# Order of work in front of two Strassen feed-forward layers: weight load, weight sums and snapshots moved

## The edit

The load of the first group's weights of `f01` moves out of `load_fast` to behind the load of `pw2`'s slot 3 (ahead of slots 4 to 7). In both fronts the weight sums, the low parts of A, B, C (of A, B before the second layer) and the addition of the squares move between VectorE's sums of x and its low parts; before the first layer `pw2`'s own low weights move there too. The gate snapshot of the first group moves ahead of the high part of the last block, the up snapshot right behind it.

```diff
+        def load_pair(sp, s, c, j):
...
+            if g == 0:
+                sp.wait_ge(h_split, conv_h0 + M)
+                sp.wait_ge(c_out, 64)
+            else:
+                sp.wait_ge(*free_pair[g, "A"])
+            sp.dma_start(place["A"].raw[:, :, :], gate[:, col:col + P].rearrange("(k p) m -> p k m", p=P)
+                         ).then_inc(p_gate_in[b], 16)
...
         def load_fast(sp, s):
...
                 for j in range(FC):
...
+                    if s.g0 + FC * c + j:
+                        load_pair(sp, s, c, j)
...
+        def gate_snapshot(act, s, g):
+            wait(act, p_prod, g - 1)
+            snapshot(act, s, g, ta, 0, 3, 1)
+
+        def up_snapshot(act, s, g):
+            wait(act, p_hlow, g - 1)
+            snapshot(act, s, g, tb, 1, 1, 2)
+
         def act_fast(act, s):
...
-                    wait(act, p_prod, g - 1)
-                    snapshot(g, ta, 0, 3, 1)
+                    if c or j:
+                        gate_snapshot(act, s, g)
                     if j:
                         silu(g - 1)
-                    wait(act, p_hlow, g - 1)
-                    snapshot(g, tb, 1, 1, 2)
+                    if c or j:
+                        up_snapshot(act, s, g)
...
-                    elif c == 0 or s is f01:
+                    elif c == 0:
                         for name in ("AB", "CD")[u - M + 2]:
+                            act_pair_high(act, g + 1, name)
+                    elif s is f01 and u == M - 1:
+                        for name in "CD":
                             act_pair_high(act, g + 1, name)
                     if c == 1:
                         m = s.order[c][u]
                         if s is f01:
                             act_x_square(act, 1, u, m, s.second.u0 + u + 1)
+                            if u == M - 1:
+                                gate_snapshot(act, f10, g + 1)
                             act_combo_high(act, s.q + 1, m % KH, m // KH)
+                            if u == M - 1:
+                                up_snapshot(act, f10, g + 1)
+                            if u == M - 3:
+                                for name in "AB":
+                                    act_pair_high(act, g + 1, name)
...
@@ dve_fast @@
-                    elif c == 0 or s is f01:
+                    elif c == 1:
+                        if s is f01 and u == M - 1:
+                            for name in "CD":
+                                dve_pair_low(dve, g + 1, name)
+                    else:
...
                             dve_combo_sums(dve, s.q + 1, m % KH, m // KH, s.second.u0 + u + 1)
+                            dve_add_square(dve, 1, u)
+                            if u == M - 3:
+                                dve_pair_sums(dve, g + 1, (0, 1))
+                            elif u == M - 2:
+                                dve_pair_sums(dve, g + 1, (2,))
+                                dve_pair_low(dve, g + 1, "B")
+                                dve_pair_sums(dve, g + 1, (3,))
                             dve_combo_low(dve, s.q + 1, m % KH, m // KH)
-                            dve_add_square(dve, 1, u)
+                            if u == M - 2:
+                                dve_pair_low(dve, g + 1, "A")
@@ sync @@
                 if j >= 5 and j % 2 and (j - 5) // 2 < M:
                     shift_copies((j - 5) // 2)
+                if j == 2 * M + RING - 1:
+                    load_pair(sp, f01, 0, 0)
@@ scalar, in front of the first Strassen layer @@
                 if m + AHEAD < M:
                     high(act, pw2.s0 + m + AHEAD)
-                elif m == M - AHEAD:
+                act_x_square(act, 0, m, m, pw2.u0 + m + 1)
+                if m == M - 1:
+                    gate_snapshot(act, f01, 0)
+                act_combo_high(act, f01.q, m % KH, m // KH)
+                if m == 2:
                     act_pair_high(act, 0, "A")
                     act_pair_high(act, 0, "B")
-                elif m == M - AHEAD + 1:
+                elif m == 4:
                     act_pair_high(act, 0, "C")
-                act_x_square(act, 0, m, m, pw2.u0 + m + 1)
-                act_combo_high(act, f01.q, m % KH, m // KH)
+                elif m == M - 1:
+                    up_snapshot(act, f01, 0)
@@ vector, in front of the first Strassen layer @@
             for m in range(M):
-                if m + AHEAD < M:
-                    low(dve, pw2.s0 + m + AHEAD)
-                elif m == M - AHEAD:
-                    dve_pair_sums(dve, 0, (0, 1, 2))
-                    dve_pair_low(dve, 0, "B")
-                    dve_pair_sums(dve, 0, (3,))
-                elif m == M - AHEAD + 1:
-                    dve_pair_low(dve, 0, "A")
-                    dve_pair_low(dve, 0, "C")
                 dve.wait_ge(w_done, pw2.s0 + m + 1)
...
                 dve_combo_sums(dve, f01.q, m % KH, m // KH, pw2.u0 + m + 1)
+                if m + AHEAD < M:
+                    low(dve, pw2.s0 + m + AHEAD)
+                dve_add_square(dve, 0, m)
+                if m == 2:
+                    dve_pair_sums(dve, 0, (0, 1))
+                elif m == 3:
+                    dve_pair_sums(dve, 0, (2,))
+                    dve_pair_low(dve, 0, "B")
+                    dve_pair_sums(dve, 0, (3,))
+                elif m == 5:
+                    dve_pair_low(dve, 0, "A")
+                elif m == 6:
+                    dve_pair_low(dve, 0, "C")
                 dve_combo_low(dve, f01.q, m % KH, m // KH)
-                dve_add_square(dve, 0, m)
```

More of the change, by code:

```diff
@@ L603, in load_ffn @@
                         load_slot(sp, s.down.s0 + 3 * p + j, i, 12, rows[:, bass.ts(4 * i + p, P)])
+        def load_pair(sp, s, c, j):
+            gate, up = (w[s.layer, s.which] for w in (ffn_w_gate, ffn_w_up))
+            g, col = s.g0 + FC * c + j, (FC * c + j) * P
+            place, b = pair_at(g), (g + 1) % 2
+            if g == 0:
[5 more added lines that the diff above has]
+                         ).then_inc(p_gate_in[b], 16)
+            if g:
+                sp.wait_ge(*free_pair[g, "B"])
+            for name, rows in (("U", up[0:KH * P, col:col + P]), ("B", up[KH * P:, col:col + P])):
+                sp.dma_start(place[name].raw[:, :, :], rows.rearrange("(k p) m -> p k m", p=P)
+                             ).then_inc(p_up_in[b], 16)
         def load_fast(sp, s):
-            gate, up, down = (w[s.layer, s.which] for w in (ffn_w_gate, ffn_w_up, ffn_w_down))
+            down = ffn_w_down[s.layer, s.which]
             for c in range(2):
                 for j in range(FC):
[L609 to L622, removed]
+                    if s.g0 + FC * c + j:
+                        load_pair(sp, s, c, j)
                 for u in range(M):
@@ L940, in act_combo_high, with snapshot @@
                 nc.scalar.activation(xc_hi[:, B11:B21, i, :], xc_raw[:, B11:B21, i, :], ACT.Copy).then_inc(xc_high, 1)
-        def act_fast(act, s):
[L944 to L948, removed]
+        def snapshot(act, s, g, dst, half, source, done):
+            act.wait_ge(p_done, 7 * g + done)
+            bank = source + 4 * group(s, (g - s.g0) // FC, (g - s.g0) % FC)
+            nc.scalar.activation(dst[:, g % 2, half * HALF:(half + 1) * HALF], ps[:, bank, 0:HALF],
+                                 ACT.Copy).then_inc(p_snap, 1)
+        def gate_snapshot(act, s, g):
[4 more added lines that the diff above has]
+            snapshot(act, s, g, tb, 1, 1, 2)
+        def act_fast(act, s):
             def silu(g):
@@ L981, in act_fast @@
                         act_narrow_high(act, s, c, 1, 0)
-                    snapshot(g, ta, 1, 3, 4)
+                    snapshot(act, s, g, ta, 1, 3, 4)
                     if c == 0 and j == 0:
@@ L989, in act_fast @@
                         act_narrow_high(act, s, c, 1, 1)
-                    snapshot(g, tb, 0, 3, 7)
+                    snapshot(act, s, g, tb, 0, 3, 7)
                 silu(g)
```

## The program it belongs to

```python
def swiglu_ffn(h, w_gate, w_up, w_down):
    return (jax.nn.silu(h @ w_gate) * (h @ w_up)) @ w_down

for i in range(DEPTH):
    x = x + 0.5 * swiglu_ffn(rms_norm(x, norm_ffn_pre[i]), ffn_w_gate[i, 0], ffn_w_up[i, 0], ffn_w_down[i, 0])
    h = rms_norm(x, norm_mix[i])
    y = conv_module(h, ...) if i % 2 == 0 else gla_mixer(h, ...)      # conv_module ends in: silu(...) @ w_pw2 + b_pw2
    x = x + y
    x = x + 0.5 * swiglu_ffn(rms_norm(x, norm_ffn_post[i]), ffn_w_gate[i, 1], ffn_w_up[i, 1], ffn_w_down[i, 1])
```

## The kernel as it stood

| | before |
|---|---|
| median of 3 runs | 2068.64 us (2066.43 to 2069.25) |
| profiled execution | 2067.86 us, span 2066.1 us, mean granted clock 0.993 |
| TensorE matmul (PE) busy | 2018.6 us, 98% |
| VectorE (DVE) busy | 1244.6 us, 60% |
| ScalarE (ACT) busy | 775.8 us, 38% |
| chain that ended last | PE 92%, DVE 4%, ACT 2%, issue 1%, DMA 1% |
| PE's first Strassen products (L819), idle before them | issue 11.5 us in 3 waits, DVE t_lo 3.0 in 1, ACT ta 1.2 in 2 |

### Profiler output for the unedited kernel

How to read it: one execution, slowest core, us unless ns; L and a number is a source line. 1 busy time by engine, 2 the same in 40 slices (tenths; PEclk the granted TensorE clock), 3 DMA queues, 4 the chain that set the end, 5 groups by cost and what they waited for, 6 DMA issues and landing times.

```text
span 2066.1 us, 37495 instructions
## 1 busy us (share of the span) xinstructions
PE 2018.6 (98%) x15845; PEld 1959.2 (95%) x15845; DVE 1244.6 (60%) x1741; ACT 775.8 (38%) x1203; POOL 96.2 (5%) x116
## 2 busy tenths in 40 slices
PE   8999999999897999999999999999999999999997
PEld 7999999997587999999999999999997999999997
DVE  4575433378678974896798479663455754444322
ACT  5322222232264551553455245422434342222222
POOL 3000001100000000000000000040000300000000
PEclk9999999999999999999999999999999999999999
DMA  5322322355321332333233223232224533223322
GB/s 150 92 87 85 91 87 85 89 149 130 86 77 52 103 111 83 93 97 109 62 103 114 81 84 102 80 105 82 79 62 125 146 89 91 86 86 92 95 85 80
DMA packets 352732, 195.48 MB, mean 95 GB/s; under 512 B 9596, under 2 KB 346718, under 8 KB 352588
## 3 DMA queue, kind: packets, MB, share of 16 engines
q1 hardware_dynamic: 346348, 185.10, 31.0%
q10 hardware_dynamic: 4560, 4.82, 0.8%
q0 software_dynamic: 1696, 3.73, 0.6%
HBM read 177.29 MB, written 8.05 MB: 90 GB/s over the span
## 4 chain that ended last, share of the span: by engine, by line
PE 92%; DVE 4%; ACT 2%; issue 1%; DMA 1%; SPq 0%; DVEq 0%
PE ps L671 49%; PE ps L819 22%; PE ps L883 13%; PE ps L682 2%; PE ps L1656 1%; PE ps L1937 1%; DVE w_lo L656 1%; PE ps L1665 1%; DVE cv L2268 0%; DMA pin<-in_gla_onorm_g 0%; DVE odd_sum L2268 0%; PE ps L1780 0%; DMA st<-in_state_gla 0%; PE ps L1788 0%; DVE x L2335 0%
## 5 line engine op out<-in xcount | busy, mean ns | idle before, releaser
L671 PE MATMUL ps<-xg_hi,w_hi 128*128 128x272 f32 x2000 | 416.0, 289 | 1.1 <-DVE tb L2285 0.7
L671 PE MATMUL ps<-xg_lo,w_hi 128*128 128x272 f32 x2000 | 411.4, 287 | 0.0
L671 PE MATMUL ps<-xg_hi,w_lo 128*128 128x272 f32 x2000 | 411.3, 287 | 0.0
L656 DVE TENSOR_TENSOR w_lo<-w_raw,w_hi 128x1024 fp32r<-128x1024 f32 (+1 forms) x193 | 240.1, 1244 | 154.7 <-ACT w_hi L646 154.5
L646 ACT ACTIVATE w_hi<-w_raw 128x1024 fp32r<-128x1024 f32 (+1 forms) x193 | 200.6, 1040 | 341.5 <-DMA w_raw<-in_ffn_w_down 165.7
L671 PEld LDWEIGHTS ps<-xg_hi,w_hi 128*128 128x128 f32 x2000 | 312.5, 188 | 4.1 <-issue 1.6
L671 PEld LDWEIGHTS ps<-xg_lo,w_hi 128*128 128x128 f32 x2000 | 313.5, 188 | 0.0
L671 PEld LDWEIGHTS ps<-xg_hi,w_lo 128*128 128x128 f32 x2000 | 312.5, 188 | 0.0
L671 PE MATMUL ps<-h_hi,w_hi 128*128 128x272 f32 x852 | 176.4, 288 | 0.6 <-DVE x L2558 0.6
L671 PE MATMUL ps<-h_lo,w_hi 128*128 128x272 f32 x852 | 175.3, 287 | 0.0
L671 PE MATMUL ps<-h_hi,w_lo 128*128 128x272 f32 x852 | 175.2, 287 | 0.0
(11 more groups left out here) (469 smaller groups left out, 4528.3 us busy)
## 6 DMA issues: line engine op xcount, KB each, us to landing
w_raw<-in_ffn_w_gate SPq DMA_DIRECT2D x44, 512.0 KB, 3.7
w_raw<-in_ffn_w_up SPq DMA_DIRECT2D x44, 512.0 KB, 3.7
w_raw<-in_ffn_w_down SPq DMA_DIRECT2D x32, 512.0 KB, 3.9
w_raw<-in_gla_w_in SPq DMA_DIRECT2D x25, 512.0 KB, 3.7
w_raw<-in_conv_w_pw SPq DMA_DIRECT2D x24, 512.0 KB, 4.1
w1a_raw<-in_ffn_w_gate SPq DMA_DIRECT2D x22, 512.0 KB, 3.9
w0a_raw<-in_ffn_w_gate SPq DMA_DIRECT2D x22, 512.0 KB, 3.8
u_shift<-uext SPq DMA_DIRECT2D x112, 66.0 KB, 2.0
```

The lines of the kernel that those rows point to most:

```text
L656: nc.vector.tensor_tensor(w_lo[n % RING][:, 0:nk, 0:P], w_raw[n % RING][:, 0:nk, 0:P], w_hi[n % RING][:, 0:nk, 0:P].bitcast(F32), ALU.subt ...
L671: last = nc.tensor.matmul(ps[:, 2 * pair + c, 0:HALF], w[r][:, k, 0:P], a[:, k0 + k, c * HALF:(c + 1) * HALF], start=(k0 + k == 0 and w is ...
```

## On the chip

Change in run time: -0.65%.

The changed kernel takes 2056.57 us (median of 4 runs, 2053.54 to 2057.74) against 2068.94 us for the kernel before in the same comparison: 12.4 us less, a ratio of 0.9935 with a 95% interval of 0.9923 to 0.9947. The profiled execution took 2057.05 us, its span 2055.2 us.

The account below looks back on a forecast made before the run. It took VectorE's waits for ScalarE's high parts and TensorE's wait for the gate snapshot as the bound in the first front, the down product holding VectorE in the second: 8 + 4.4 = 12.4 us, 2056.2 us, range 2052.5 to 2061.5.

Parts of the forecast that it names:

- First front, said to be 8 us: First front: the earlier gate snapshot and filled VectorE waits win about 8.7 us, taken as 8 because the clock may fall.
- Second front, said to be 4.4 us: Second front: filling wins 1.3 us and VectorE's vanished wait for the statistic 3.0 us, together about 4.4 us.
- 1.3 us of filling: Second front: VectorE is held by the down product, so filling its waits wins only some 1.3 us.
- 3.0 us of wait for the statistic: Second front: TensorE starts product 6 about 3.8 us earlier, so VectorE's 3.04 us wait for the statistic falls away.
- TensorE keeps its full clock in this front: Second front: starting product 6 earlier, TensorE may keep its full clock instead of 0.51 over 5.5 us.
- VectorE becomes the limit behind it: Second front: once the wait for the statistic falls away, VectorE becomes the limit, leaving a gain of about 4.4 us.
- some 7 us earlier to the end of the eight blocks: First front: filling VectorE's 8.9 us of waits for ScalarE's high parts brings it some 7 us earlier there.
- 1.7: First front: about 1.7 us of VectorE's waits stay open, as the last late blocks have too little to put in.
- way to slower: Projection: three early loads hold back its last four slots, TensorE stalls, about 2074 us; slower by over 0.2%: chance 0.04.
- the clock in the first front: First front: TensorE's clock may still fall while it waits, so the gain is taken as 8 instead of 8.7 us.
- 8.7 us: First front: VectorE some 7 us earlier, plus its 1.85 us wait for the statistic gone, together about 8.7 us.
- the wait for D's low part: First front: TensorE then waits mostly for the last low part of the weights (D), about 3 us.

## Review

### Why the prediction was right, and where a term was off

The main cause of the 12.4 us: VectorE, which takes its work in a fixed order, no longer stands still behind ScalarE in the first front. Before, VectorE waited 8.9 us there for high parts that ScalarE had still to make (four waits of 1.5 us, four of 0.7), while other work stood behind these waits in its queue. With the squares' additions and the weights' sums and low parts put between, and the weights loaded early enough for that, these waits are 0.9 us. With this order and the early load, but with the two snapshots left where they were, the kernel took 2061.29 us, so that 8.4 of the 12.4 us stayed; with the snapshots moved alone only 4.9 us were won. The Trainium skill, "Perfetto Trace Analysis", section "Tensor Engine Instruction (MATMUL, LD_WEIGHTS)", says that ScalarE and VectorE take their instructions strictly in order; the trace agrees, since with the load put back VectorE stood 9.16 us before one sum with other work behind it.

The share of each front is read between three starts of TensorE: from the first product of the projection ahead of the first front to the first down product behind that front, and from there to the last down product of the same kind in the second layer.

First front, said to be 8 us: 8.0 measured. With the snapshots put back 5.2 of these 8.0 us stayed, with the snapshots alone there were 1.0. So the order on VectorE and the load that it needs carry this front, and the early snapshot adds 2.8 us on top, once VectorE is early enough for it to matter.

Second front, said to be 4.4 us (1.3 us of filling and 3.0 us of wait for the statistic, which add up to 4.3): 4.6 measured. Here the snapshots alone gave 3.1 and the order without them 1.8. TensorE keeps its full clock in this front, as was hoped (granted clock 1.00 where before it was 0.51 over 5.5 us), and that is half of the front's gain: TensorE is busy 2.3 us less for the same products, and waits 2.3 us less. That VectorE becomes the limit behind it fits the rows but was not tested: TensorE's longest wait there is 1.4 us for a ScalarE copy where it was 0.6, and ScalarE's own longest wait shortly ahead of that copy is 2.34 us for VectorE.

Two terms inside the first front's 8 us were mis-sized, and a cost was left out. VectorE was to come some 7 us earlier to the end of the eight blocks: counted from the projection's first product it begins D's low part at 641.06 - 582.49 = 58.6 us instead of 645.17 - 580.55 = 64.6, so 6.0 us earlier. The filling itself won more than was said. Only 0.9 us stayed open in its waits instead of 1.7, and 1.9 us of waits for the high parts of the projection's own weights, which the sum had left out, went too. But the early load brought a new wait of 3.81 us, which the prediction had put only into its way to slower: three loads of together 1 MB ahead of the projection's slot 4 (one load of 0.5 MB of its weights) in one queue made ScalarE's high part of that slot start at 602.21, 6.9 us behind the slot's issue. With the load issued one slot later the slot's high part starts 3.8 us behind its issue, VectorE waits 0.7 us for the next slot's instead, it comes to D's low part 9.1 us earlier than before, the first front wins 11.0 us, and the kernel is at 2053.76 us. So the way to slower took place, but on VectorE and for 3 us, not on TensorE, which had no wait in the projection behind its first product.
The second term was the clock in the first front. The prediction lowered 8.7 us (7 and 1.85, which add up to 8.85) to 8 because TensorE's clock might fall in the wait for D's low part. That wait came (2.85 us), and the granted clock stayed at 1.00. VectorE's reading of the statistic came 70.7 - 62.7 = 8.0 us earlier, with no wait left; what is missing to 8.7 went to the new wait for slot 4 and not to the clock. The prediction gave the first front nothing for the lower clock of before; TensorE is busy 1.9 us less there for the same products, so that over both fronts about a third of the gain shows as clock.

The forecast of 2056.2 us against 2056.57 is therefore closer than its parts deserve. The mechanism held, and each front was right within 0.2 us; but in the first front filling worth some 9 us where 7 were said, a wait of some 3 us that was left out and a price of 0.7 us for the clock that was not paid cancelled, and that was luck.

### What to carry to other kernels

Where two engines hand work to and fro (sum, high part, low part), list the waits of the one that is always busy otherwise in that stretch, and put ready work between its two steps; the sum of these waits, less what cannot be filled, is a first estimate of what the stretch can win (8.9 us of waits here, of which 0.9 stayed). A change of order needs its data earlier: look where the moved load now stands in its queue, and which load behind it is wanted first; here one place later took the wait from 3.81 to 0.7 us and another 3 us off the first front in the trace. Test the parts each alone in each stretch: the same change was carried by VectorE's order in one front and mostly by the early snapshot in the other.

### What the runs showed of the hardware

How long TensorE waits did not by itself tell whether its clock falls. Busy time by stretch (stretch, length, PE, PEld, DVE, ACT, POOL, granted clock, DMA share, GB/s), in the kernel after around its wait of 2.85 us:

```profile
639.30:642.30 3.00, 0.18 (x2) 0.00 (x0) 2.80 (x4) 2.86 (x5) 0.00 (x0) 1.00 0.00 0
642.30:645.00 2.70, 2.67 (x18) 2.51 (x19) 2.70 (x5) 0.88 (x1) 0.00 (x0) 1.00 0.00 0
```

and with the snapshots put back, around its wait of 2.76 us in the second front:

```profile
1010.00:1012.80 2.80, 0.04 (x2) 0.04 (x1) 1.94 (x4) 2.76 (x5) 0.00 (x0) 1.00 0.01 3
1012.80:1015.50 2.70, 2.70 (x15) 2.70 (x16) 2.70 (x6) 1.22 (x3) 0.00 (x0) 0.67 0.00 0
1015.50:1017.80 2.30, 2.30 (x15) 2.30 (x14) 0.65 (x2) 0.54 (x1) 0.00 (x0) 0.65 0.00 0
```

Two waits of nearly the same length: behind the first the clock stays at its upper level (2.4 GHz) throughout, behind the second TensorE starts again at the upper level and only then spends part of the next 5 us at the lower one (1.2 GHz), while it is busy. In the kernel before, the lower level was there behind waits of 3.00, 6.12 and 3.76 us (granted clock 0.55 over the next 1.0 us, 0.52 over 3.4 and 0.51 over 5.5). A forecast that takes a fixed price for the clock from the length of a wait near 3 us can be off by about 1.6 us: behind the second wait 27 products took 1017.78 - 1012.79 = 5.0 us, where they would take 3.4 us at 0.126 us each, their spacing at the upper level.
